# A hybrid decoder layer on eight cores: late weights asked for before a wait, memory norms placed later, and another order inside each attention head

## The chip, the cores and the metric

The kernel runs on all eight cores of one Trainium2 chip. Each core computes 128 of the 1,024 output tokens; every core holds its own window of 1,024 tokens of the input and runs the same program, with nothing exchanged between cores. The time is the device time of the slowest core in microseconds. Engines are named as in the profile: PE is TensorE (PEld its weight loads), DVE VectorE, ACT ScalarE, POOL GpSimd, SP SyncE.

## What is computed

One decoder layer in float32, with three sublayers. The first runs two token mixers on the same input projection: differential attention (8 heads, two softmax maps each) and an RWKV-7 recurrence (16 heads of 64), which are gated, merged and projected. The second is cross-attention into 256 memory tokens, which are layer-normed first. The third is a SwiGLU network.

```python
proj = x @ w_in[l]                     # q|k|v of the attention, r|k|v and low-rank columns, two gates
p = softmax(q k^T * scale + bias);  attn = p[:, :, 0] - lam * p[:, :, 1];  o = rms_norm(attn @ v)
state = state * w_t + sa * b_t + v_t * k_t          # the recurrence, one step per token
mixed = sigmoid(gate_a) * y_da + sigmoid(gate_b) * y_rw
x = layer_norm(ALPHA * x + mixed @ w_mix_out[l])
m = layer_norm(mem);  ck, cv = split(m @ w_ckv[l])  # the memory's norms
x = layer_norm(ALPHA * x + cross_attention(x, ck, cv) @ w_co[l])
x = layer_norm(ALPHA * x + (silu(gate) * up) @ w_ffn_out[l])
```

## The kernel before

Three stages follow each other, with a barrier of all engines between them (line 167): `attention_stage`, `recurrence_stage`, `own_stage`.

Matrices are multiplied as three products of fp32r parts, high times high, high times low and low times high (`product`, lines 257 to 259). A weight tile of 512 KB is an item of `Split`: SP (or ACT) loads it into a raw slot, ACT casts the high part (line 238), DVE subtracts to get the low part (line 244), and PE waits for that low part. `Split.load` waits for the low part of the item that had the raw slot before.

**Attention.** For each head h, PE computes the scores (line 441, four products of 512 columns over 64 rows: two maps c, two halves of the keys), turns the output of the head before (449), projects the keys of head h+1 in two halves and then its queries (`project`), waits for the combined map on DVE (639), turns it (455), waits for ACT's copies of the turned map (549) and multiplies with the values (463). After the last head's scores `low_rank` projects the low-rank columns and two blocks of gate columns in place of keys and queries. At the end ACT stores the last output, loads the sigmoid table (559) and takes a tanh (561), and the barrier follows.

**Recurrence.** A loop over groups n = -1 to 31, four per pair of heads. Each engine works through a group in a written order of nine slots; PE fills the slots with projections for the next pair. In groups 27 to 30 there is no next pair, and the slots hold the late products: the two gates and the attention's projection, 24 items of `LATE`, each one product over 128 rows of weights with 1,024 columns. They take the late slots 0 to 25, counted from the third slot of group 27; nine slots make a group.

Every second group needs the inverses of 16 by 16 blocks, numbered k (k = n // 2 for group n). SP carries them: `gather(k)` writes maps to memory (810) and reads them back as blocks (815); POOL inverts them (`substitute`, 1854 to 1857); `scatter(k)` writes the result (820) after waiting for POOL (819) and reads it back in two layouts (825, 830); POOL expands them (1869, 1874), and `join16` of group 2k on PE (1080) waits for that. All of it stands in one queue on SP with the weight loads. LATE items 2 to 4 and 12 to 17 are asked for by ACT, 5 to 11 and 18 to 23 by SP; the loop `for n in range(-1, GROUPS - 2, 2)` in SP's block sets where. `window_free` waits until the input window is no longer read, as the late items' raw slots and the memory rows lie over it.

The memory rows (`key_rows`, 1 MB, line 858) are normed in the late slots 2 to 6: statistics and normalization on DVE (1630 to 1637), the logarithm and exponential on ACT (1372, 1373). They are turned by PE in the late slots 28 and 31 (975).

## Time and profile before

| what | us |
|---|---|
| median of 3 runs | 1155.61 |
| lowest and highest of them | 1147.05 and 1212.06 |
| the profiled execution, slowest core's device time | 1148.01 |
| its span on core 1, the slowest | 1146.2 |
| spans of the eight cores | 1130.8 to 1146.2 |

The span runs from the first to the last instruction of one core; the profiled execution's own time is 1.8 us more. PE is busy for 1026.4 us of it, DVE for 607.9, ACT for 503.8, POOL for 259.3. Attention fills the first 301.6 us, the recurrence the stretch to 888.7 us, the rest is `own_stage`. The recurrence's groups 27 to 31 begin at about 774, 811, 834, 853 and 874 us.

### The profile page before, as it was taken

To read this page: it belongs to the slowest core of one execution; us is meant where nothing else is said; L and a number is where in the kernel's file an instruction comes from. 1 tells how busy PE (TensorE), PEld (TensorE's weight loads), DVE (VectorE), ACT (ScalarE), POOL (GpSimd) and SP (SyncE) were. 2 spreads that over 40 slices of the span, in tenths; PEclk is the share of its full clock that TensorE was granted. 3 is DMA by queue.
4 is the path that set the end of the run, shared out by engine and by line. 5 is a ranking of instruction groups with operands and counts; after the bars stand their busy time and mean duration, and the time that the engine had idled before them with its cause. 6 is when DMAs were issued, how large, how long until landed. Compare 5 with 4: busy or idle time off the path is not lost. (4 is left out here: it accounts for less than half of the span.)

```text
span 1146.2 us, 29749 instructions; the slowest of 8 cores (1130.8 to 1146.2 us)
## 1 busy us (share of the span) xinstructions
PE 1026.4 (90%) x11208; PEld 781.5 (68%) x11208; DVE 607.9 (53%) x978; ACT 503.8 (44%) x781; POOL 259.3 (23%) x689
## 2 busy tenths in 40 slices
PE   5999999999599999999999999995795989879995
PEld 4876787877477767677767676774574767657773
DVE  2312345455155545555555555463762566568886
ACT  3211133333363535353535453442542655547773
POOL 1000100000004555455554545452510100000000
PEclk9999899999799999999999999998796989989998
DMA  8611312120233121222222222226481767649991
GB/s 195 177 37 38 79 37 74 38 55 1 56 99 87 38 45 40 44 42 44 37 44 42 44 42 43 43 41 203 155 262 40 261 213 259 207 122 310 309 348 50
DMA packets 147786, 123.35 MB, mean 108 GB/s; under 512 B 71216, under 2 KB 120128, under 8 KB 147648
## 3 DMA queue, kind: packets, MB, share of 16 engines
q1 hardware_dynamic: 144240, 109.99, 34.6%
q0 software_dynamic: 2112, 6.75, 2.4%
q10 hardware_dynamic: 1296, 4.72, 1.2%
q8 instruction: 93, 1.52, 0.5%
q14 instruction: 45, 0.37, 0.1%
HBM read 114.61 MB, written 6.83 MB: 106 GB/s over the span
## 5 line engine op out<-in xcount | busy, mean ns | idle before, releaser
L257 PE MATMUL PS<-x_high,high 128*128 128x512 f32 (+2 forms) x544 | 217.9, 400 | 6.7 <-DVE low L244 6.6
L259 PE MATMUL PS<-x_high,low 128*128 128x512 f32 (+2 forms) x544 | 199.0, 366 | 0.0
L258 PE MATMUL PS<-x_low,high 128*128 128x512 f32 (+2 forms) x544 | 198.6, 365 | 0.0
L244 DVE TENSOR_TENSOR low<-late_raw,high 128x1024 fp32r<-128x1024 f32 (+1 forms) x113 | 134.7, 1201 | 48.3 <-ACT high L238 46.4
L238 ACT CAST high<-late_raw 128x1024 fp32r<-128x1024 f32 (+1 forms) x113 | 116.1, 1034 | 68.3 <-PE PS L259 50.5
L244 DVE TENSOR_TENSOR low<-raw,high 128x1024 fp32r<-128x1024 f32 x53 | 65.4, 1235 | 121.6 <-ACT high L238 121.5
L257 PEld LDWEIGHTS PS<-x_high,high 128*128 128x128 f32 x544 | 103.5, 190 | 34.7 <-issue 13.0
L1854 POOL TENSOR_TENSOR substitution_term<-blocks_inverted,blocks 64x15 f32<-64x15 f32 (+7 forms) x240 | 87.2, 363 | 125.8 <-DMA blocks<-maps_out 93.4
L259 PEld LDWEIGHTS PS<-x_high,low 128*128 128x128 f32 x544 | 103.6, 190 | 17.3
L258 PEld LDWEIGHTS PS<-x_low,high 128*128 128x128 f32 x544 | 104.0, 191 | 10.3 <-issue 0.5
L1856 POOL TENSOR_TENSOR blocks_inverted<-blocks_inverted,substitution_term 64x15 f32<-64x15 f32 (+7 forms) x240 | 86.8, 362 | 34.7 <-POOL substitution_term L1854 0.4
L238 ACT CAST high<-raw 128x1024 fp32r<-128x1024 f32 x53 | 55.7, 1051 | 70.3 <-PE PS L259 51.2
L257 PE MATMUL PS<-high,turned_high 128*128 128x512 f32 (+1 forms) x160 | 65.0, 406 | 9.2 <-DVE low L244 5.6
L257 PE MATMUL PS<-high,x_high 128*128 128x512 f32 x128 | 52.9, 413 | 15.3 <-DVE low L244 12.9
L258 PE MATMUL PS<-low,turned_high 128*128 128x512 f32 (+1 forms) x160 | 62.3, 389 | 0.0
L259 PE MATMUL PS<-high,turned_low 128*128 128x512 f32 (+1 forms) x160 | 62.2, 389 | 0.0
L1732 DVE TENSOR_TENSOR joined<-PS,const_sb 128x256 f32<-128x256 f32 x64 | 27.1, 423 | 61.3 <-PE PS L1080 50.9
L1869 POOL TENSOR_TENSOR turned_inverse<-inverse_blocks_by_head,const_sb 128x128 f32<-128x128 f32 x64 | 28.1, 460 | 130.6 <-DMA inverse_blocks_by_chunk<-blocks_back 130.6
L1727 DVE TENSOR_SCALAR state<-PS,chunk_end_decay 128x64 f32<-128x64 f32 x120 | 33.6, 280 | 41.3 <-PE PS L1215 40.0
L258 PE MATMUL PS<-low,x_high 128*128 128x512 f32 x128 | 51.8, 405 | 0.0
L259 PE MATMUL PS<-high,x_low 128*128 128x512 f32 x128 | 51.7, 404 | 0.0
L257 PEld LDWEIGHTS PS<-high,turned_high 128*128 128x128 f32 x160 | 30.9, 193 | 23.6 <-issue 17.8
(298 smaller groups left out, 1955.4 us busy)
## 6 DMA issues: line engine op xcount, KB each, us to landing
raw<-in_w_in SPq DMA_DIRECT2D x53, 512.0 KB, 5.1
late_raw<-in_w_ffn_in SPq DMA_DIRECT2D x31, 512.0 KB, 8.2
late_raw<-in_w_ffn_out SPq DMA_DIRECT2D x16, 512.0 KB, 8.8
late_raw<-in_w_ckv SPq DMA_DIRECT2D x14, 512.0 KB, 12.7
more_raw<-in_w_ffn_in SPq DMA_DIRECT2D x9, 512.0 KB, 6.6
raw<-in_xT SPq DMA_DIRECT2D x8, 512.0 KB, 9.1
maps_out<-update_maps SPq DMA_DIRECT2D x32, 128.0 KB, 4.2
late_raw<-in_w_co SPq DMA_DIRECT2D x8, 512.0 KB, 5.4
```

The costliest lines, as they stand in the source:

```text
L238: self.nc.scalar.copy(self.parts(n)[0], self.view(self.raw, self.raw_of[n], shape)).then_inc(self.hi_out, 1)
L244: self.nc.vector.tensor_tensor(low, self.view(self.raw, self.raw_of[n], shape), high, ALU.subtract).then_inc(self.lo_out, 1)
L257: mm(out, left[0], right[0], start=start, stop=False)
L258: mm(out, left[0], right[1], start=False, stop=False)
L259: return mm(out, left[1], right[0], start=False, stop=stop)
L1727: v.tensor_scalar(H[:, (c + 1) % 4, :], PS[:, STATE + cc, l * CHUNK:(l + 1) * CHUNK], chunk_end[:, i % 2, c:c + 1], None, ALU.mult).then_i ...
L1732: return v.tensor_tensor(dst, quads(both(bank, 0, P)), m.half(which).unsqueeze(1).unsqueeze(1).to_broadcast([P, 2, 2, CHUNK]), ALU.mult)
L1854: chain.link(nc.gpsimd.tensor_tensor(part, inv[:, 0:c, j:j + 1].to_broadcast([CHUNK, c, n]), lt[:, j:j + 1, c:BLOCK].to_broadcast([CHUNK, ...
L1856: chain.link(nc.gpsimd.tensor_tensor(inv[:, 0:c, c:BLOCK], inv[:, 0:c, c:BLOCK], part, ALU.add))
L1869: nc.gpsimd.tensor_tensor(TH16[:, n % 2, cc, :, :].rearrange("p l (b i) -> p l b i", i=BLOCK), src.unsqueeze(2).to_broadcast([P, 2, NB, BL ...
```

## The change

It has three parts. (1) SP's loop: the wait for the window and the loads of LATE items 5 to 7 move from after `scatter(14)` to before it; items 8 to 11 and the memory rows come right behind `scatter(14)`, ahead of `gather(15)`; items 18 to 23 come before `scatter(15)` instead of behind it. (2) The memory's norms move from the late slots 2 to 6 to the slots 20 to 24 on DVE and ACT, with a table load at slot 18, and the table load at the start of `own_stage` goes. (3) In the attention the order on PE becomes: scores, keys of the next head in two halves with the turned output between them, the turned maps, the queries of the next head, the product with the values. The scores go by halves, with the two maps next to each other. Queries use another PSUM bank; gate block 0 takes the queries' place after the last head, gate block 1 follows the last product with the values, and the table load and the tanh come ahead of storing the last output.

```diff
-            def low_rank():
-
-                split.ready(pe, at["lora"])
-                pe.wait_ge(k_out, DA_HEADS)
-                for half in range(2):
-                    last = channels(at["lora"], PS[:, half, :], slice(half * HALF, (half + 1) * HALF))
-                last.then_inc(split.used, 1)
-                pe.wait_ge(exped, 2 * DA_HEADS)
-                for j in range(2):
-                    split.ready(pe, at["gate", j])
-                    channels(at["gate", j], PS[:, 5 + j, 0:2 * P], slice(S - 2 * P, S)).then_inc(split.used, 1)
-
-            def project(h):
-                split.ready(pe, at["K", h])
-                if h:
-                    pe.wait_ge(k_out, h)
-                for half in range(2):
-                    last = channels(at["K", h], PS[:, half, :], slice(half * HALF, (half + 1) * HALF))
-                last.then_inc(split.used, 1)
+            def project_gate(j):
+
+                split.ready(pe, at["gate", j])
+                channels(at["gate", j], PS[:, 5 + j, 0:2 * P], slice(S - 2 * P, S)).then_inc(split.used, 1)
+
+            def project_keys(key, half):
+
+                split.ready(pe, at[key])
+                last = channels(at[key], PS[:, half, :], slice(half * HALF, (half + 1) * HALF))
+                if half:
+                    last.then_inc(split.used, 1)
+
+            def project_query(h):
                 split.ready(pe, at["Q", h])
-                if h >= 2:
-                    pe.wait_ge(out_stored, h - 1)
-                channels(at["Q", h], PS[:, 2, 0:OWN], slice(OWN0, S)).then_inc(split.used, 1)
+                channels(at["Q", h], PS[:, 5 if h else 2, 0:OWN], slice(OWN0, S)).then_inc(split.used, 1)
 
             def score(h):
                 pe.wait_ge(k_out, h + 1)
                 pe.wait_ge(q_out, h + 1)
                 if h:
-                    pe.wait_ge(exped, 2 * h)
                     pe.wait_ge(turned_out, 2 * h)
                 else:
                     pe.wait_ge(bias_out, 4)
-                for c in range(2):
-                    rows = slice(DA_HD * c, DA_HD * c + DA_HD)
-                    for half in range(2):
+                for half in range(2):
+                    for c in range(2):
+                        rows = slice(DA_HD * c, DA_HD * c + DA_HD)
                         last = mm(PS[:, 4 + 2 * c + half, :], qT[rows, h % 2, :],
                                   kT[rows, h % 2, half * HALF:(half + 1) * HALF], start=True, stop=True)
-                    last.then_inc(scores, 1)
+                        if half:
+                            last.then_inc(scores, 1)
...
-            def attend(h):
+            def turn_maps(h):
                 pe.wait_ge(combined, h + 1)
                 for r in range(2):
                     for t in range(4):
                         last = turn(PS[:, 3 + r, t * P:(t + 1) * P], attn[:, (4 * r + t) * P:(4 * r + t + 1) * P],
                                     m.c(C_IDENT))
                     last.then_inc(turned, 1)
+
+            def attend(h):
+                if h:
+                    pe.wait_ge(out_stored, h)
                 for t in range(NT):
                     if t % 4 == 0:
                         pe.wait_ge(turned_out, 2 * h + t // 4 + 1)
-                    if t == 0:
-                        pe.wait_ge(q_out, min(h + 2, DA_HEADS))
                     last = mm(PS[:, 2, P:2 * P], attnT[:, t * P:(t + 1) * P], vtok[:, t, h * P:(h + 1) * P],
                               start=t == 0, stop=t == NT - 1)
                 last.then_inc(out_mm, 1)
 
-            project(0)
+            for half in range(2):
+                project_keys(("K", 0), half)
+            project_query(0)
             pe.wait_ge(const_in, 16)
             pe.wait_ge(grid_in, 16)
             for h in range(DA_HEADS):
@@ -474,13 +470,18 @@
                     last.then_inc(flip_mm, 1)
             for h in range(DA_HEADS):
                 score(h)
-                if h:
-                    turn_output(h - 1)
+                pe.wait_ge(k_out, h + 1)
+                for half in range(2):
+                    project_keys(("K", h + 1) if h + 1 < DA_HEADS else "lora", half)
+                    if h and half == 0:
+                        turn_output(h - 1)
+                turn_maps(h)
                 if h + 1 < DA_HEADS:
-                    project(h + 1)
+                    project_query(h + 1)
                 else:
-                    low_rank()
+                    project_gate(0)
                 attend(h)
+            project_gate(1)
...
             for h in range(DA_HEADS):
-                if h:
-                    store_output(h - 1)
                 for c in range(2):
                     act.wait_ge(maxed, 2 * h + c + 1)
                     act.wait_ge(combined, h)
                     a.activation(prob[:, c, :], PS[:, 4 + 2 * c:6 + 2 * c, :].rearrange("p b n -> p (b n)"), ACT.Exp,
                                  bias=nmax[:, c:c + 1], accum_out=lsum[:, c:c + 1]).then_inc(exped, 1)
+                if h:
+                    store_output(h - 1)
...
+                if h == DA_HEADS - 1:
+                    shift_gate(0, "mu_gate")
                 act.wait_ge(out_mm, h + 1)
...
-            store_output(DA_HEADS - 1)
             a.preload_act_table_set("sigmoid_and_others")
             act.wait_ge(lora_mixed, 1)
             a.activation(lora[0:LORA, :], lora[0:LORA, :], ACT.Tanh)
+            shift_gate(1, "mu_gate2")
+            store_output(DA_HEADS - 1)
...
+            def mix_gate(j, name):
+
+                dve.wait_ge(lora_prev, j + 2)
+                v.scalar_tensor_tensor(out=m.gate_lora[:, j, :], in0=PS[:, 5 + j, P:2 * P], scalar=m.kept(name),
+                                       in1=gprev[:, j, :], op0=ALU.mult, op1=ALU.add).then_inc(lora_mixed, 1)
...
-                v.tensor_scalar(qT[:, h % 2, :], PS[:, 2, 0:OWN], DA_HD ** -0.5, None, ALU.mult).then_inc(q_out, 1)
+                v.tensor_scalar(qT[:, h % 2, :], PS[:, 5 if h else 2, 0:OWN], DA_HD ** -0.5, None, ALU.mult).then_inc(q_out, 1)
...
+                if h == DA_HEADS - 1:
+                    mix_gate(0, "mu_gate")
...
+            mix_gate(1, "mu_gate2")
...
-                    else:
-                        window_free()
-                        load_late(AHEAD, AHEAD + 3)
-                        sp.dma_start(mem[:, :, :], d["mem"][0].rearrange("(t p) n -> p t n", p=P)).then_inc(mem_in, 16)
                 elif i + 1 < PAIRS:
                     split.load(sp, at["V", i + 1])
                 elif i + 1 == PAIRS:
                     load_late(1, 2)
                 if maps_in(n) is not None:
                     gather(maps_in(n))
-                if i == PAIRS and n % G == G - 1:
-                    load_late(AHEAD + 3, PRIMED)
+                if n == GROUPS - G - 3:
+                    window_free()
+                    load_late(AHEAD, AHEAD + 3)
                 if n % G == 1 and i + 1 < PAIRS:
                     load_up(i + 1)
+                if i == PAIRS and n % G == G - 1:
+                    load_late(PRIMED + BY_ACT, len(LATE))
                 if maps_in(n) is not None:
                     scatter(maps_in(n))
-            load_late(PRIMED + BY_ACT, len(LATE))
+                if n == GROUPS - G - 3:
+                    load_late(AHEAD + 3, PRIMED)
+                    sp.dma_start(mem[:, :, :], d["mem"][0].rearrange("(t p) n -> p t n", p=P)).then_inc(mem_in, 16)
             weights.prefetch(sp)
...
-                if slot in (3, 5):
-                    t = (slot - 3) // 2
+                if slot in (21, 23):
+                    t = (slot - 21) // 2
...
+                elif slot == 18:
+                    a.preload_act_table_set("natural_log_exp_and_others")
...
-                if slot == 2:
+                if slot == 20:
                     dve.wait_ge(mem_in, 16)
...
-                elif slot == 4:
+                elif slot == 22:
...
-                elif slot == 6:
+                elif slot == 24:
...
-            a.preload_act_table_set("natural_log_exp_and_others")
```

SP's queue around the move, from the second of the last late loads of the loop on. `maps_out`, `blocks`, `blocks_back` and the two `inverse_blocks` are the transfers of gather and scatter; before:

```order
L231 DMA raw<-in_w_in 128x1024
L810 DMA maps_out<-update_maps 64x8x64 x2
L815 DMA blocks<-maps_out 64x16x16
L820 DMA blocks_back<-blocks_inverted 64x2x256
L825 DMA inverse_blocks_by_head<-blocks_back 128x8x16
L830 DMA inverse_blocks_by_chunk<-blocks_back 64x8x16 x2
L231 DMA late_raw<-in_w_in 128x1024 x3
L858 DMA key_rows<-in_mem 128x2x1024
L810 DMA maps_out<-update_maps 64x8x64 x2
L815 DMA blocks<-maps_out 64x16x16
L231 DMA late_raw<-in_w_in 128x1024 x4
L820 DMA blocks_back<-blocks_inverted 64x2x256
```

and now:

```order
L231 DMA raw<-in_w_in 128x1024
L821 DMA maps_out<-update_maps 64x8x64 x2
L826 DMA blocks<-maps_out 64x16x16
L231 DMA late_raw<-in_w_in 128x1024 x3
L831 DMA blocks_back<-blocks_inverted 64x2x256
L836 DMA inverse_blocks_by_head<-blocks_back 128x8x16
L841 DMA inverse_blocks_by_chunk<-blocks_back 64x8x16 x2
L231 DMA late_raw<-in_w_in 128x1024 x4
L883 DMA key_rows<-in_mem 128x2x1024
L821 DMA maps_out<-update_maps 64x8x64 x2
L826 DMA blocks<-maps_out 64x16x16
L231 DMA late_raw<-in_w_da_proj 128x1024 x6
```

Three loads now stand ahead of the last scatter but one, four more and the memory rows ahead of the last gather, and the six of the attention's projection ahead of the last scatter.

PE's queue in one head, between the queries' or keys' products and the next head's; before, from the last product of the queries on:

```order
L259 MATMUL PS<-x_high,low 128x128
L455 MATMUL PS<-const_sb,own_receptance 128x128 x8
L463 MATMUL PS<-v_tokens,attn_turned 128x128 x8
L441 MATMUL PS<-keys,queries 128x512 x4
L449 MATMUL PS<-const_sb,out_normed 128x128
L257 MATMUL PS<-x_high,high 128x512
```

and now, from the last product of the keys to the first of the queries, and from the last of the queries on:

```order
L259 MATMUL PS<-x_high,low 128x512
L447 MATMUL PS<-const_sb,own_receptance 128x128 x8
L257 MATMUL PS<-x_high,high 128x128
...
L259 MATMUL PS<-x_high,low 128x128
L457 MATMUL PS<-v_tokens,attn_turned 128x128 x8
L432 MATMUL PS<-keys,queries 128x512 x4
L257 MATMUL PS<-x_high,high 128x512
```

The 24 products of the queries stand between the turned maps and the product that needs their copies.

## Rows read from the trace of the kernel before

**Rows 1.** The page's head: the span and the slowest core.

```profile
span 1146.2 us, 29749 instructions; the slowest of 8 cores (1130.8 to 1146.2 us)
```

**Rows 2.** What PE waited for: us in total, times, longest us.

```profile
PE PS L257 <- DVE low L244: 42.7, 15, 14.8
PE PS L1080 <- POOL inverse L1874: 6.3, 4, 2.3
PE PS L463 <- ACT attn_turned L549: 4.5, 8, 0.6
```

**Rows 3.** Timeline of PE, one head: start, us, instructions, idle before and releaser.

```profile
210.86 1.06 PE L455 MATMUL PS<-const_sb,own_receptance 128*128 128x128 f32 x8
212.47 2.02 PE L463 MATMUL PS<-v_tokens,attn_turned 128*128 128x128 f32 x16 [0.55 <-ACT attn_turned L549]
214.42 1.99 PE L441 MATMUL PS<-keys,queries 64*128 64x512 f32 x8
...
230.32 1.06 PE L455 MATMUL PS<-const_sb,own_receptance 128*128 128x128 f32 x8
```

**Rows 4.** Timeline of ACT and DVE in that head and the next.

```profile
211.63 1.07 ACT L549 COPY attn_turned<-PS 128x512 f32<-128x512 f32 x2 [1.13 <-PE PS L455]
...
224.73 1.28 DVE L639 SCALAR_TENSOR_TENSOR own_receptance<-prob,attn_small 128x1024 f32<-128x1024 f32 x1 [0.17 <-DVE prob L636]
```

**Rows 5.** Timeline of ACT, DVE, PE and POOL in the same stretch.

```profile
774.43 1.34 ACTq L231 DMA_DIRECT2D late_raw<-in_w_in  x3
...
796.89 1.04 ACT L238 CAST high<-late_raw 128x1024 fp32r<-128x1024 f32 x1 [9.35 <-DMA late_raw<-in_w_in]
...
802.94 1.29 DVE L1630 BATCH_NORM_STATS2 mem_stats<-key_rows 128x6 f32<-128x512 f32 x2 [15.60 <-DMA key_rows<-in_mem]
...
805.81 0.77 PE L257 MATMUL PS<-high,own_x_high 128*128 128x512 f32 x1 [14.78 <-DVE low L244]
...
793.97 0.86 POOL L1869 TENSOR_TENSOR turned_inverse<-inverse_blocks_by_head,const_sb 128x128 f32<-128x128 f32 x2 [14.70 <-DMA inverse_blocks_by_chunk<-blocks_back]
...
837.86 0.87 POOL L1869 TENSOR_TENSOR turned_inverse<-inverse_blocks_by_head,const_sb 128x128 f32<-128x128 f32 x2 [9.73 <-DMA inverse_blocks_by_chunk<-blocks_back]
```

**Rows 6.** Timeline of SP's queue in groups 27 and 28.

```profile
779.34 0.57 SPq L820 DMA_DIRECT2D blocks_back<-blocks_inverted  x1
...
785.48 5.61 SPq L231 DMA_DIRECT2D late_raw<-in_w_in  x3
...
792.41 1.73 SPq L810 DMA_DIRECT2D maps_out<-update_maps  x2
...
828.20 0.58 SPq L820 DMA_DIRECT2D blocks_back<-blocks_inverted  x1
```

**Rows 7.** PE's groups by shape, 286.3 to 292 us: busy, mean ns, idle.

```profile
L257 PE MATMUL PS<-x_high,high 128*128 128x256 f32 x16 | 4.5, 283 | 0.0
```

**Rows 8.** Timeline of PE and ACT at the attention's end.

```profile
297.59 0.30 PE L449 MATMUL PS<-const_sb,out_normed 128*128 128x128 f32 x1 [1.98 <-DVE out_normed L652]
298.29 1.28 ACT L559 ACT_TABLE_LOAD   x1
301.62 2.08 PE L894 MATMUL PS<-lora,lora_up 64*128 64x512 f32 x4 [3.73 <-PEq L167]
```

**Rows 9.** Timeline of PE: two products over different row halves, 512 columns each.

```profile
363.96 1.13 PE L894 MATMUL PS<-lora,lora_up 64*128 64x512 f32 x4 [1.23 <-DVE own_receptance L1625]
```

**Rows 10.** DVE's statistics on the memory rows, and how long late loads took to land.

```profile
L1630 DVE BATCH_NORM_STATS2 mem_stats<-key_rows x4: 676/686/696, 802.9 to 809.4; 128x6 f32<-128x512 f32 x4
...
DMA to landing us min/median/max: 5.1/10.7/16.1
```

**Rows 11.** Stretches: PE, PEld, DVE, ACT, POOL busy, PEclk, DMA share, GB/s.

```profile
805.80:811.20 5.40, 5.39 (x13) 3.78 (x14) 4.26 (x8) 3.23 (x5) 2.25 (x8) 0.50 0.85 196
811.20:833.80 22.60, 20.28 (x271) 15.16 (x270) 15.23 (x21) 13.78 (x18) 13.64 (x24) 0.91 0.39 149
833.80:852.90 19.10, 18.11 (x263) 13.82 (x262) 12.46 (x18) 10.52 (x14) 3.37 (x8) 1.00 0.86 249
```

More of the change, by code:

```diff
@@ L512, in shift_low_rank, with shift_gate @@
                              scale=m.col("mu_lora")).then_inc(lora_prev, 1)
-                for j, name in enumerate(("mu_gate", "mu_gate2")):
-                    split.wait_used(act, at["gate", j])
-                    a.activation(gprev[:, j, :], PS[:, 5 + j, P - 1:2 * P - 1], ACT.Identity,
-                                 scale=m.col(name)).then_inc(lora_prev, 1)
+            def shift_gate(j, name):
+                split.wait_used(act, at["gate", j])
+                a.activation(gprev[:, j, :], PS[:, 5 + j, P - 1:2 * P - 1], ACT.Identity,
+                             scale=m.col(name)).then_inc(lora_prev, 1)
             def take_keys(h):
```

4 lines of the change are left out of this document (removed).

## The prediction, made before the changed kernel ran

> **What bounds the kernel now.** I read the page's head first: the slowest core spans 1146.2 us, the fastest 1130.8 [rows 1]. Then PE's waits [rows 2], since PE is busy nine tenths of the span: of its idle time 42.7 us are waits for low parts of weights, one of them alone 14.8 us; 4.5 us are eight waits for ACT's copies of the turned maps, one per head; 6.3 us are waits for POOL's expanded inverses, which shows that the chain PE, SP, POOL, SP, POOL is close to binding all along the recurrence. The change works on the first two and moves the third.
>
> In a head, PE turns the maps (1.06 us), sits 0.55 us until ACT has copied them, and multiplies with the values; then come the scores [rows 3]. ACT's two copies take 1.07 us from 211.63 [rows 4]: with nothing between, they cannot be hidden.
>
> The large wait is at 791.0 to 805.8 [rows 5]. SP was held by its wait for the inverted blocks k=14 until 779.34, then carried those blocks and asked for items 5 to 7 only at 785.48 [rows 6]. The first landed for ACT's cast at 796.89. DVE could have made its low part at 798, but stood in its own queue before the memory's statistics, waiting 15.60 us for the memory rows, until 802.94. So two causes overlap in one wait: the late request reaches to about 799, the memory rows reach on to 805.8. The change takes both away.
>
> **The attention, costed.** Sum: 4.5 + 2.8 + 0.4, that is 7.7 us less.
>
> - The queries' 24 products of 128 columns now stand between the turned maps and the product with the values. They outlast the copies (1.1 us), so the eight waits, 4.5 us, go. What could be late next is the combined map, now wanted before the queries: it is ready 11.6 us after the scores' start (224.73 + 1.28 against 214.42 [rows 3, 4]), while PE comes to it 13.1 us after that start (230.32 less 214.42 [rows 3], less the queries, whose 24 shorter products can't take more than the 2.8 us of a gate block below). 1.5 us to spare, so no new wait.
> - Gate block 1 now runs after the last product with the values. Both gate blocks are 48 products of 256 columns in the 5.65 us up to 292 [rows 7], 2.8 us each. This block now lies under ACT's root and DVE's normalization, for which PE waits 1.98 us [rows 8], and under the table load. 2.8 us leave the path.
> - From the last product with the values (295.6 us) to the next stage's first product it takes 6.0 us: PE's wait, ACT storing, a table load of 1.28 us, a tanh, the barrier [rows 8]. Now load and tanh start at once, but the gate's shift, its mix and the store follow: I count 5.6 us. Gain 0.4, between -0.5 and 2.
> - The scores' new order: I take nothing. Eight instructions last 1.99 us [rows 3], two per product, 0.5 us a product, though the third product already changes from map 0 (rows 0 to 63) to map 1 (rows 64 to 127). Two products of 512 columns over different halves, one right behind the other, take 1.13 us with four instructions [rows 9]: the same pace. Neighbours on different rows did not run beside each other. If they did, each head would lose half of the scores, about 0.9 us, 7 us in all; the later first map costs nothing, as DVE still normalizes the old output then.
> - The Trainium skill, page "TensorE: Matmul & The Clock Gate", section "Part 3: Packing small matmuls", says that matmuls in different row groups run concurrently. By it the scores would give those 7 us.
>
> **The late weights, costed.** Sum: 14.8 + 2.7 + 1.0 - 0.5 - 2.5 - 1.5, that is 14.0 us less.
>
> - The wait goes: 14.8 us. Items 5 to 7 are asked for at about 774.4, when ACT asks for 2 to 4 [rows 5], instead of 785.5. Three more loads then share the engines with ACT's; late loads took 5.1 to 16.1 us to land, 10.7 at the median [rows 10], so item 5 lands by about 785 and PE wants it at 791.
> - After that wait PE ran at half clock (0.50 of 2.4 GHz, its level of 1.2 GHz) for 5.4 us [rows 11]: that work takes half, 2.7 us less.
> - In the next 22.6 us the clock is 0.91: about 2 us lost. I take half of it, 1.0, since a short idle may remain.
> - The memory's norms are 4 x 0.69 us of statistics on DVE [rows 10] and two passes over 1,024 columns, for which the nearest row is 1.28 us each [rows 4]: at most 5.3 us. They leave group 28, where DVE is busy 15.2 of 22.6 us, and enter group 29, where it has 12.5 of 19.1 [rows 11]. It fits, but items' low parts stand behind: 0.5 us net, between -2 and 3. The memory rows are asked for 50 us ahead, so their wait is gone. ACT's table load at slot 18 is hidden by its idle half; the one taken out of `own_stage` stood beside PE's first products, so it gives nothing.
> - What is late next: the inverses for group 28. POOL's expansion waited 14.7 us, until 793.97 [rows 5], and needs two pairs of operations, 1.7 us, so group 28 can start at 795.6. PE would be through group 27 at 793.8 (791.0 plus two items, 2.8 us). But the scatter's first transfer, at 779.34 [rows 6], now stands behind three loads. I put the wait at 2.5 us; ends 0 and 10.
> - The same for group 30. `gather(15)` was issued at 792.41 and POOL's result was there at 828.20 [rows 6], expanded from 837.86 on [rows 5]; join16 can start at 839.5. Four loads and the memory rows now stand in front instead of three and the memory rows, but the earlier three are done. PE would reach group 30 at about 838, from 852.9 before. Price 1.5 us; ends 0 and 7.
> - Items 18 to 23 ahead of `scatter(15)`: the last of these loads waits for item 13's low part, at about 810, while the scatter has nothing to send before 823 or so. No cost, and 13 us to spare.
> - The Trainium skill, page "DMA: Bandwidth & Descriptors", section "Queues, rings and completion order", says that SP's transfers share one ring per DMA engine and are consumed in ring order. That speaks against the change: the blocks queue behind weights. The diagonal blocks' slow landing under load (POOL's 14.7 us) agrees.
>
> Both parts lie on PE's path, and the stages behind follow PE and only shift. The slowest core may then be another, whose wait was shorter. From 21.7 I take 21: 1148.0 - 21 = **1127 us**, 1.8% less. The profiled execution (1148.0) lies 0.7% below the median of the runs shown (1155.6), between that and the lowest (1147.1).
>
> **The rivals.**
>
> - *Row halves run side by side.* For it: halves of 64 rows leave the other half of the array free, if a product uses only its own. Against it: the pace of both rows that show it [rows 3, 9]. It gives 7 us more, 1120. The page on TensorE cited above states that rule. Chance 0.10.
> - *The inverses bind.* For it: POOL waits are there all along [rows 2], and both scatter and gather get weights in front. With 8 us at group 28 and 5 at group 30 in place of 2.5 and 1.5, it gives 1127 + 9 = 1136. Chance 0.22.
> - *The attention's wait moves.* The combined map or the queries' copy is late and PE waits 0.5 us again in each head: 1131. Against it: the 1.5 us to spare. Chance 0.08.
> - *The request is not earlier.* `window_free` waits for the last values' projection and the two copies of the own tokens. ACT, behind the same condition, asked at 774.43 [rows 5]. Should SP get through only at 780, item 5 comes at 791 and part of the wait stays; 6 us of the 14.8 return: 1133. Chance 0.06.
> - *Slower.* SP's small transfers behind the weights each take the worst time of a late load, 16.1 us [rows 10]. From 779.34: blocks written at 795.4, read back at 813.2 with issue time, group 28 at 815, 4 us later than before. SP asks for four loads and the memory after 797, gathers from 802; maps land at 818, blocks at 835; POOL's inversion (I put it at 20 of the 35.8 us between gather and result [rows 6]) ends at 855, and as before 11.3 us pass to join16: group 30 at 866 against 852.9. 13 us lost, 7.7 gained: 1153. It decides for slower once group 30 starts later than 860.6 by the old clock. Against it: with the median of 10.7 us for each, the same count ends at 850. Chance 0.04.
>
> The forecast has 0.50.
>
> **From the cases to the numbers.** The forecast's own spread, from the ends above, is 1119 to 1135. 0.9 of the chance lies in cases from 1120 to 1136; with their spreads and the level of the runs, up to 0.7% above the profile, the range is 1114 to 1143. A measurement of this kernel tells about 2% from no change; 2% off 1148 is 1125. The forecast lies just above it: 0.4 of its chance counts as faster, with the first rival and a small share of the others for a median that stands above the profiled run: 0.42 faster, 0.54 within 2%, 0.04 slower.
>
> **What would show it.** Right: no wait of PE for ACT's copies in the heads; head periods of 18.9 us; the eight score instructions still at 2 us; the next stage's first product 7 to 8 us earlier; no wait above 3 us for a low part in group 27 and a clock of 1.00 there and in group 28; group 28 at 15 us and group 30 at 14 us before their old places, less the attention's part. Wrong: waits of join16 for POOL above 5 us in groups 28 or 30; PE waiting for the combined map; a score block of 1.1 us; DVE's norms followed by PE waits for low parts in group 29; a longer last stage, which would mean that the time comes back in the stream of the last weights.

## The result, and the profile after

The changed kernel takes 1131.68 us at the median of four runs (1129.48 to 1136.08); the kernel before, over its four runs, 1154.83. In some executions the cores of one die or of both show a lower granted clock and take some per cent longer, whatever the kernel; the ratios leave these executions out. The ratio is 0.987, with a 95% interval of 0.983 to 0.991: 1.3% faster, inside the 2% within which a measurement of this kernel counts as no change. The slowest core's span falls from 1146.2 to 1134.3 us, the mean over the eight cores from 1138.1 to 1127.3.

The page's head, and what PE waited for (us in total, times, longest us), of the changed kernel on its slowest core, 3:

```profile
span 1134.3 us, 29743 instructions; the slowest of 8 cores (1118.0 to 1134.3 us)
...
PE PS L257 <- DVE low L244: 26.7, 14, 12.2
...
PE PS L1092 <- POOL inverse L1888: 22.5, 5, 10.3
```

Beside [rows 2]: the waits for ACT's turned maps are gone, those for low parts fell from 42.7 to 26.7 us, and those for POOL's inverses rose from 6.3 to 22.5. (The 12.2 us are the kernel's first weight, the 10.3 us the wait at group 28. Core 3 is the core with the longest wait there; core 1 was it before.) Where the time went is told by the stages, each from the start of one group of PE's instructions to the start of the next, in us, as the mean of the eight cores of the profiled execution (the last stage up to PE's last instruction):

| | first scores to the recurrence's first product | on to group 0 | groups 0 to 26 | 27 | 28 | 29 | 30 | 31 | last stage |
|---|---|---|---|---|---|---|---|---|---|
| before | 165.7 | 74.4 | 398.0 | 34.4 | 22.6 | 18.9 | 14.8 | 19.2 | 246.4 |
| after | 154.7 | 75.2 | 398.0 | 25.6 | 23.1 | 23.9 | 17.0 | 19.2 | 245.9 |

The attention gives 11.1 us, 3.4 more than forecast. The late weights, forecast at 14.0, give 8.9 in group 27 and lose 7.7 in groups 28 to 30: 1.2 us are left. (The wait before a group's first product, the `join16`, counts in the group before. Group 31 began at 869.3 us on core 1 of the kernel before, not at 874.)

**The attention.** PE's timeline of one head, core 3:

```profile
207.61 2.00 PE L457 MATMUL PS<-v_tokens,attn_turned 128*128 128x128 f32 x16
209.54 1.99 PE L432 MATMUL PS<-keys,queries 64*128 64x512 f32 x8
217.05 0.27 PE L441 MATMUL PS<-const_sb,out_normed 128*128 128x128 f32 x1
222.63 1.03 PE L447 MATMUL PS<-const_sb,own_receptance 128*128 128x128 f32 x8
226.13 2.00 PE L457 MATMUL PS<-v_tokens,attn_turned 128*128 128x128 f32 x16
```

The period is 18.52 us (226.13 less 207.61) against 19.46 [rows 3], and no idle time is left in it. The turned output stands between the halves of the keys' projection, 7.5 us behind the scores' start. At the stage's end (PE and ACT, the same core) the tanh's table is loaded 4.1 us before the next stage's first product, and not on its path as at 298.29 in [rows 8]:

```profile
285.12 1.28 ACT L563 ACT_TABLE_LOAD   x1
...
286.62 0.27 PE L441 MATMUL PS<-const_sb,out_normed 128*128 128x128 f32 x1
...
289.20 1.13 PE L906 MATMUL PS<-lora,lora_up 64*128 64x512 f32 x4 [2.32 <-PEq L167]
```

That product also runs at 1.13 us for four instructions, where it took 2.08 after a wait of 3.73 [rows 8].

**The late weights.** SP's queue on core 3, first of the kernel before:

```profile
773.20 0.57 SPq L820 DMA_DIRECT2D blocks_back<-blocks_inverted  x1
776.05 0.37 SPq L825 DMA_DIRECT2D inverse_blocks_by_head<-blocks_back  x1
...
780.90 1.32 SPq L810 DMA_DIRECT2D maps_out<-update_maps  x2
793.12 0.59 SPq L815 DMA_DIRECT2D blocks<-maps_out  x1
```

and of the changed kernel:

```profile
764.65 1.29 SPq L231 DMA_DIRECT2D late_raw<-in_w_in  x3
769.54 0.58 SPq L831 DMA_DIRECT2D blocks_back<-blocks_inverted  x1
779.73 0.38 SPq L836 DMA_DIRECT2D inverse_blocks_by_head<-blocks_back  x1
780.16 3.55 SPq L841 DMA_DIRECT2D inverse_blocks_by_chunk<-blocks_back  x2
783.75 5.70 SPq L231 DMA_DIRECT2D late_raw<-in_w_in  x4
789.49 0.52 SPq L883 DMA_DIRECT2D key_rows<-in_mem  x1
790.11 5.84 SPq L821 DMA_DIRECT2D maps_out<-update_maps  x2
806.72 0.59 SPq L826 DMA_DIRECT2D blocks<-maps_out  x1
```

The request is as early as meant. The blocks k=14 pay for it: they are written from 769.54, read back only from 779.73, and POOL can expand them at 796.59. The maps k=15 follow four loads and the memory rows and are in at 806.7, 16.6 us after the request (12.2 before). At the mean of the cores SyncE asks for them 21.3 us after the start of group 27, where it was 15.2, and the second has landed 16.9 us later, where it was 12.0. Timeline of POOL and PE there:

```profile
796.59 0.86 POOL L1883 TENSOR_TENSOR turned_inverse<-inverse_blocks_by_head,const_sb 128x128 f32<-128x128 f32 x2 [27.13 <-DMA inverse_blocks_by_chunk<-blocks_back]
...
798.63 0.70 PE L1092 MATMUL PS<-turned_inverse,update_maps 64*64 64x64 f32 x16 [10.31 <-POOL inverse L1888]
...
842.92 0.71 PE L1092 MATMUL PS<-turned_inverse,update_maps 64*64 64x64 f32 x16 [4.43 <-POOL inverse L1888]
...
844.15 0.63 PE L258 MATMUL PS<-low,attn_high 128*128 128x512 f32 x1
```

10.31 us is the worst of the cores at group 28; the others show 0 to 4.2, the mean is 3.3. At group 30 every core waits 4.2 to 6.6 us, mean 5.0, and pays again: the windows of groups 27 to 30 of core 0 (PE, PEld, DVE, ACT, POOL busy, PEclk, DMA share, GB/s) show the clock at 0.65 in group 30, which then lasts 18.1 us against 14.2 before. (At the mean of the cores the granted clock in group 30 is 0.75, where it was 0.99.)

```profile
762.40:785.90 23.50, 18.67 (x317) 14.29 (x317) 14.46 (x25) 10.62 (x15) 6.11 (x17) 1.00 0.85 287
785.90:806.80 20.90, 20.13 (x270) 15.10 (x270) 12.47 (x18) 13.86 (x18) 6.13 (x13) 0.92 0.83 270
806.80:830.90 24.10, 18.09 (x259) 13.71 (x258) 17.21 (x26) 12.42 (x19) 14.57 (x30) 0.98 0.28 71
830.90:849.00 18.10, 14.65 (x253) 11.93 (x254) 5.85 (x12) 5.97 (x13) 1.24 (x3) 0.65 0.69 264
```

### The profile page after: what moved, and what is told of

It reads as the page before. It is cut to its first block and busy times, and to the rows that moved or that the text cites. A ratio compares the mean times of both kernels' runs of the same rounds, so it can differ in the third digit from the quotient of the medians.

```text
span 1134.3 us, 29743 instructions; the slowest of 8 cores (1118.0 to 1134.3 us)
## 1 busy us (share of the span) xinstructions
PE 1022.4 (90%) x11208; PEld 780.6 (69%) x11208; DVE 609.2 (54%) x978; ACT 501.6 (44%) x781; POOL 262.3 (23%) x689
## 5 line engine op out<-in xcount | busy, mean ns | idle before, releaser
L257 PE MATMUL PS<-x_high,high 128*128 128x512 f32 (+2 forms) x544 | 220.3, 405 | 5.6 <-DVE low L244 5.6
L1868 POOL TENSOR_TENSOR substitution_term<-blocks_inverted,blocks 64x15 f32<-64x15 f32 (+7 forms) x240 | 89.8, 374 | 133.0 <-DMA blocks<-maps_out 100.6
L257 PE MATMUL PS<-high,x_high 128*128 128x512 f32 x128 | 52.1, 407 | 15.1 <-DVE low L244 12.8
## 6 DMA issues: line engine op xcount, KB each, us to landing
late_raw<-in_w_ffn_in SPq DMA_DIRECT2D x31, 512.0 KB, 11.1
```

The source lines that it names most:

```text
L257: mm(out, left[0], right[0], start=start, stop=False)
L1868: chain.link(nc.gpsimd.tensor_tensor(part, inv[:, 0:c, j:j + 1].to_broadcast([CHUNK, c, n]), lt[:, j:j + 1, c:BLOCK].to_broadcast([CHUNK, ...
```

## The experiments

The theory after the two traces: the attention is worth 11 us through hidden waits and hidden ends of instructions; the late weights exchange one wait for others, because the small transfers of the blocks share what carries the weights. Stage lengths below are means over the eight cores of one profiled execution, read as in the table above. Runs that share a part agree there to about 1 us: groups 27 to 30 take 90.7 and 90.1 us in the two runs with the old late part, 88.5 to 89.6 in the four with the changed one. Not so groups 0 to 26, whose code no run changes: they take 398.0 us in the kernels before and after and 391.3 to 396.2 in all later runs. So mean spans of different runs can't be compared to better than some 7 us, and the stages and the ratios, each against the kernel before on its own chip, decide.

**The two parts apart.** `attn_only` has only the hunks in `attention_stage`, `late_only` only the others.

> The kernel before with the attention's part of the change alone. My theory after the two traces: the attention gives practically the whole gain. Stage from the first scores to the recurrence's first product 154.7 us (mean of the cores; 165.75 before), the recurrence as before: group 27 at 34.4 us, group 28 at 22.6, group 30 at 14.7. Time about 11 us below the kernel before. By the prediction's own sum (7.7 us for the attention, 14 for the weights) it would be 7.7 us below, and most of the gain would be missing.

> The kernel before with the late weights' part alone (SyncE's order and the memory's norms at slots 20 to 24). Theory: the wait in group 27 goes (group 27 about 25.5 us, 8.9 less), and comes back as waits of the doubling's first products for GpSimd's inverses in groups 28 and 30 and as half clock: groups 28 to 30 together 8 us longer; net -1 us, within 3 us of the kernel before. The prediction's sum says 14 us less.

`attn_only`: attention 154.4 us, 11.3 less than before; groups 27 to 30 together 90.1 (90.7 before). `late_only`: attention 165.5, groups 27 to 30 25.6, 23.1, 23.3 and 16.6, together 88.5; its time is 0.9997 of the kernel before (interval 0.994 to 1.005). `attn_only` has no ratio that can be used (median 1150.55, its fastest execution 1132.18), so its verdict rests on the stages. The parts add up, 11.3 and 2.2 us against the 12.3 of both: the attention is nearly all of the gain.

**Are the scores' order and the queries' place what gives it?** `old_scores` loops over the maps outside and the halves inside:

```
-                for half in range(2):
-                    for c in range(2):
-                        rows = slice(DA_HD * c, DA_HD * c + DA_HD)
+                for c in range(2):
+                    rows = slice(DA_HD * c, DA_HD * c + DA_HD)
+                    for half in range(2):
```

> The changed kernel with the score products in the old order, map by map. By the prediction the order is worth nothing: eight instructions in 1.99 us in both, the stage from the first scores to the recurrence's first product 154.7 us within 0.3. If neighbouring products on different row halves ran side by side, the old order would be about 7 us slower here.

PE's timeline of `old_scores`, core 3, two heads:

```profile
205.10 1.99 PE L432 MATMUL PS<-keys,queries 64*128 64x512 f32 x8
...
223.63 1.99 PE L432 MATMUL PS<-keys,queries 64*128 64x512 f32 x8
```

The same 1.99 us and the same period of 18.53; the stage takes 154.5 us. Neighbouring products on different row halves do not run beside each other here, in either order, and the order is worth nothing. By the rule of the Trainium skill, page "TensorE: Matmul & The Clock Gate", section "Part 3: Packing small matmuls", cited in the prediction, it would have been 7 us; for these fp32 products of 64 rows the measurement decides.

`values_at_once` puts the queries back behind the product with the values:

```
-                if h + 1 < DA_HEADS:
-                    project_query(h + 1)
-                else:
-                    project_gate(0)
                 attend(h)
+                if h + 1 < DA_HEADS:
+                    project_query(h + 1)
+                else:
+                    project_gate(0)
```

> The changed kernel with the product with the values right behind the turned maps again, and the next queries (gate block 0 in the last head) behind it. The prediction: the queries' products are what hides ScalarE's two copies, so PE waits about 0.55 us per head for them again (4.5 us in all), and the scores now also wait for VectorE's copy of the queries (about 0.5 us each in seven heads). Stage from the first scores to the recurrence's first product 159 to 163 us against 154.7. Rival (the gain comes from elsewhere): it stays within 1 us of 154.7.

Measured: 181.0 us for the stage, 26 more than the changed kernel, where 4 to 8 were expected; the direction was right, the size far off. The whole kernel takes 1.011 of the kernel before (1.008 to 1.014). What PE waited for in it (total, times, longest), and its timeline:

```profile
PE PS L457 <- ACT attn_turned L552: 13.9, 8, 1.9
...
PE PS L432 <- DVE queries L627: 7.4, 8, 2.4
```

```profile
217.16 1.03 PE L447 MATMUL PS<-const_sb,own_receptance 128*128 128x128 f32 x8
...
220.05 2.02 PE L457 MATMUL PS<-v_tokens,attn_turned 128*128 128x128 f32 x16 [1.86 <-ACT attn_turned L552]
...
225.42 3.68 PE L432 MATMUL PS<-keys,queries 64*128 64x512 f32 x8 [0.72 <-DVE queries L627]
```

The wait is 1.86 us, not 0.55: ACT casts a weight (1.05 us from 218.37) ahead of its copies, which the changed kernel hides under the queries. And after the two waits the scores of some heads run at half clock (granted clock 0.67 from 224.0 to 229.2 us), 3.68 us for 1.99: such heads last 23.0 us, the others 21.35, against 18.52. The queries' place keeps these waits away. The run loses more than the change had gained, 26 us for 11, so it doesn't measure the gain's size; that is read from the head's period. The 3.5 us at the stage's end are read from the two traces alone, no run takes them apart.

**What holds the blocks up?** `act_asks_3`: ScalarE asks for items 5 to 7, behind its 2 to 4 (`for t in range(FIRST, AHEAD + 3)`), and SyncE does not (`load_late(AHEAD, AHEAD + 3)` is out). `act_asks_7`: ScalarE asks for all ten items 2 to 11 at once (`range(FIRST, PRIMED)`), SyncE for the memory rows behind `gather(15)`.

> The changed kernel, but ScalarE asks for items 5 to 7 (behind 2 to 4), not SyncE, whose queue then holds nothing ahead of the first blocks' transfers of k=14. Theory (order in SyncE's ring): the transfers of the inverted blocks k=14 land in about 3 us as before instead of 10.1, 4.6 and 11.0; the wait for the expanded inverses at group 28 (10.3 us on core 3, 2 to 4 on the others) goes below 2 us on every core; group 30's wait stays at 4 to 6 us. Core 3 gains some 8 us, others 2 to 4. Rival (the sixteen DMA engines are shared, whichever ring asks): the transfers stay at 8 to 11 us and nothing changes.

> The changed kernel, but ScalarE asks for all ten items 2 to 11 in the order in which PE wants them, and SyncE asks for the memory rows only behind the gathering of the blocks k=15, ahead of items 18 to 23. Theory of ring order: both waits for inverses (groups 28 and 30) go below 2 us, the clock in groups 28 to 31 is 0.95 or more, and groups 27 to 30 together take 8 to 12 us less than in the changed kernel (89.5 us, mean of the cores); time about 1122. Rival (shared engines): the same transfers are slow under ten loads in a row and the gain is under 2 us. A third possibility: the memory rows come too late for VectorE at slot 20 and PE waits for low parts in group 29 or 30.

The first is a miss of my theory. With the loads on ACT's queue the write of the blocks k=14 still takes 6.8 us to land (mean of the cores; 7.6 in the changed kernel, 3.5 before), and the wait at group 28 is 3.0 us (3.3). With ten loads asked for it is 8.8 us to land and 6.3 us of wait, and ACT, which needs 4.9 to 7.6 us to ask for them, makes PE wait 2.7 to 5.4 us for its tokens (4.0 at the mean). The expected 8 to 12 us became 1.3. So not the order in one ring holds the blocks up, but how many weights are in flight.

The traces of all fourteen kernels, eight cores each, bear this out. Counted are the loads of 512 KB asked for but not landed when SyncE issues the write of the blocks k=14, beside the time to the write's landing in us:

| loads in flight | all on ScalarE's queue: cores, landing | some on SyncE's queue: cores, landing |
|---|---|---|
| 0 to 2 | 24, 2.7 | 0 |
| 3 | 19, 4.9 | 2, 3.6 |
| 4 | 9, 6.2 | 15, 5.8 |
| 5 | 7, 7.4 | 0 |
| 6 | 5, 8.6 | 23, 8.7 |
| 7 to 9 | 8, 8.9 | 0 |

With six in flight the write takes as long with nothing of weights ahead of it in its own queue as with some; above six it hardly grows. The same section of the Trainium skill that the prediction cited (page "DMA: Bandwidth & Descriptors", section "Queues, rings and completion order") also says that each DMA engine takes turns between the queues that have work; that loads of the other queue slow the write agrees with this, and speaks against ring order as the cause. Why the delay is the same from either queue no run shows. `act_asks_7` did remove the wait at group 30 on all cores but one (0.3 us there) and brought group 29 to 18.8 us: there SyncE asked for the maps k=15 12 us before group 28, where it was 4 in the changed kernel, and they landed 12.0 us later instead of 16.9. Its third possibility came too, in part: in group 30 PE waits 1.7 us for a low part.

`mem_later` moves only the memory rows' request behind `gather(15)`:

```
                 if n == GROUPS - G - 3:
                     load_late(AHEAD + 3, PRIMED)
-                    sp.dma_start(mem[:, :, :], ...).then_inc(mem_in, 16)
```

> The changed kernel, with only the memory rows' request moved behind the gathering of the blocks k=15. Theory: the 1 MB of rows is what stands ahead of that gathering; the wait for inverses at group 30 (4.2 to 6.6 us on every core) goes to under 2 us and group 29 from 23.9 to about 20 us; groups 27 and 28 stay as in the changed kernel. Rival: the four loads ahead of it do as much harm, and the wait stays above 3 us.

The wait at group 30 falls from 5.0 to 3.2 us, group 29 from 23.9 to 22.1: the rival's number. Each of the two maps' transfers still needs 12.4 us to land (15.1 in the changed kernel, 10.5 before), behind and beside the four loads.

**The old wait, taken apart.** `norms_only` has SyncE's order of before and the norms of the change.

> The kernel before with the memory's norms alone moved to slots 20 to 24, SyncE's order as it was. The prediction read the 14.8 us wait in group 27 as two causes that overlap: the late request reaches to about 799, the memory rows on to 805.8. By that reading this takes about 7 us out of group 27 (34.4 to about 27.5) and puts nothing back (groups 28 to 30 within 2 us). Rival: the loads themselves land late, behind the memory rows, and group 27 stays above 31 us.

Group 27 takes 26.5 us, 7.9 less than before, as the prediction's two causes have it. But group 28 takes 32.9, 10.3 more, and there the expectation missed. SP, ACT, DVE and PE on core 3:

```profile
791.50 1.83 SPq L810 DMA_DIRECT2D maps_out<-update_maps  x2
...
808.89 0.59 SPq L815 DMA_DIRECT2D blocks<-maps_out  x1
809.53 2.33 SPq L231 DMA_DIRECT2D late_raw<-in_w_in  x4
...
814.85 1.04 ACT L238 CAST high<-late_raw 128x1024 fp32r<-128x1024 f32 x1 [11.79 <-DMA late_raw<-in_w_in]
...
815.99 1.22 DVE L244 TENSOR_TENSOR low<-late_raw,high 128x1024 fp32r<-128x1024 f32 x1 [10.47 <-ACT high L238]
817.13 0.42 DVE L1734 TENSOR_TENSOR joined<-PS,const_sb 128x256 f32<-128x256 f32 x1
...
817.70 0.70 PE L1089 MATMUL PS<-joined,inverse 64*64 64x64 f32 x16 [10.88 <-DVE joined L1734]
```

SyncE waits 16 us for the maps to land before it asks for items 8 to 11, DVE stands before item 8's low part, and the joined maps that PE needs stand behind it: 8.1 to 13.2 us of PE's time, 10.5 at the mean. In the kernel before, SyncE stood at the same place for 12 us, and PE's wait for the low part in group 27, 11.9 us at the mean, hid it. So taking away the one wait brought out another of nearly its size.

**Can both be had?** `blocks_first` asks in another order:

```
-                if n == GROUPS - G - 3:
-                    window_free()
-                    load_late(AHEAD, AHEAD + 3)
...
                 if n == GROUPS - G - 3:
-                    load_late(AHEAD + 3, PRIMED)
+                    window_free()
+                    load_late(AHEAD + 1, PRIMED)
```

with items 2 to 5 on ScalarE and the memory rows behind `gather(15)`.

> The changed kernel with its requests in the order of need: ScalarE asks for items 2 to 5 at once, SyncE first carries the inverted blocks k=14, then asks for items 6 to 11, gathers the blocks k=15, and asks for the memory rows only then. Theory (what counts is how much weight traffic is in flight while the small transfers run, whichever ring carries it): the transfers of k=14 land in 3 to 5 us each, the wait for inverses at group 28 is under 2 us on most cores, at group 30 under 2 us; group 27 takes 22 to 23 us, group 28 21, group 29 19, group 30 14 to 16: groups 27 to 30 together 78 to 80 us against 89.5 in the changed kernel, time about 1122 where the changed kernel has 1132. Rival: items 6 and 7 now come too late and PE waits for their low parts in group 27 for 3 to 6 us, so that the gain is under half of this.

The wait at group 28 is gone on every core, but the rival's wait for low parts in group 27 is there on every core too, 1.5 to 10.5 us, 5.1 at the mean (7.86 us on core 3 for item 6's low part: ScalarE had asked for items 12 to 14 at 764.85 to 768.22, ahead of 6 to 11), and at group 30 3.8 us stay. Groups 27 to 30: 88.7 us, no better than the change.

`in_order_N` then lets ScalarE alone ask, in the order of need, N items ahead:

```
-                if PRIMED <= t + PRIMED - 2 < PRIMED + BY_ACT:
-                    split.load(act, at[LATE[t + PRIMED - 2]])
+                if t + 6 < PRIMED + BY_ACT:
+                    split.load(act, at[LATE[t + 6]])
...
-                        for t in range(FIRST, AHEAD):
+                        for t in range(FIRST, 6):
```

SyncE keeps the blocks, the memory rows behind `gather(15)`, and items 18 to 23.

> The same with ScalarE eight items ahead (2 to 7 at once). Theory: two more loads are in flight when the blocks k=14 are carried, whose transfers take 4 to 7 us; the wait at group 28 is 0 to 3 us; groups 27 to 30 together 79 to 84 us. If the rival for six ahead holds, this one is the better of the two.

> The changed kernel, with ScalarE asking for items 2 to 5 at once and then for one more item with each late step, always six ahead of the one that PE works on, up to item 17; SyncE carries only the blocks, and asks for the memory rows behind the gathering of k=15. The traces of the runs so far show ScalarE asking for items 12 to 14 before items 6 to 11 are in, and engines full for 20 us. Theory (total traffic in flight and its order decide): the transfers of k=14 land in 2.5 to 5 us, those of the gathering of k=15 in 5 to 9, no wait above 2 us in group 27, none above 2 us for inverses at groups 28 and 30; groups 27 to 30 together 77 to 81 us against 89.5 in the changed kernel; time 1120 to 1124. Rival (six ahead is too little, the loads land late one by one): waits for low parts of 1 to 2 us with each item and groups 27 to 30 at 88 us or more.

> As the run six ahead, but five ahead (ScalarE asks for 2 to 4 at once, as before and after). Groups 27 to 30 took 86.4 us with eight ahead and 84.6 with six. Theory (weights in flight delay the blocks k=14): group 27, 29.6 and 27.1 us there, falls again to about 25, through shorter waits for inverses at group 28, and groups 27 to 30 take 82 to 83 us; time about 1123. Rival (five are too few under load): PE waits for low parts in group 27 or 28 and the sum is back at 85 us or more.

| | weights in flight at the write | blocks k=14, write to landing | PE's wait at 28 | at 30 | groups 27 to 30 | groups 0 to 26 | mean span | ratio to before (95%) |
|---|---|---|---|---|---|---|---|---|
| before | 1.9 | 3.5 | 0 | 0 | 90.7 | 398.0 | 1138.1 | 1 |
| after | 5.0 | 7.6 | 3.3 | 5.0 | 89.5 | 398.0 | 1127.3 | 0.987 (0.983 to 0.991) |
| act_asks_3 | 4.6 | 6.8 | 3.0 | 5.3 | 89.0 | 395.0 | 1123.3 | none |
| act_asks_7 | 8.1 | 8.8 | 6.3 | 0 | 88.2 | 394.6 | 1127.2 | 0.989 (0.981 to 0.997) |
| in_order_8 | 5.3 | 7.7 | 6.7 | 0.1 | 86.4 | 395.0 | 1120.6 | 0.985 (0.982 to 0.989) |
| in_order_6 | 3.9 | 5.7 | 6.5 | 0 | 84.6 | 394.1 | 1116.5 | 0.983 (0.981 to 0.985) |
| in_order_5 | 2.8 | 4.5 | 2.6 | 0 | 82.5 | 391.3 | 1113.7 | 0.986 (0.980 to 0.993) |

The landing time follows the number of loads in flight: 8.8 us with 8.1 of them at the mean, 7.7, 5.7 and 4.5 with 5.3, 3.9 and 2.8 (ten, six, four and three were asked for in a row, and some had landed when the write came). Of the 13.6 us by which the mean span of `in_order_5` lies under the changed kernel's, groups 27 to 30 make 7.0; 6.7 are groups 0 to 26, which the change of order doesn't touch. The direction is the theory's, the sizes were too hopeful: with six ahead the landing takes 5.7 us (2.5 to 5 expected) and 6.5 us of wait stay at group 28 (under 2 expected), with eight 7.7 us (4 to 7) and 6.7 (0 to 3), since the reads behind the write are slow too: from the write to the landing of the last read it is 18.2 us with six ahead, 17.0 in the changed kernel, 12.9 with five ahead. The sums missed by 3.6 and 2.4 us; for five ahead 82.5 us is what was expected, with group 27 at 22.7. At group 30 next to no wait is left. With eight, six and five ahead PE waits 1.6 to 1.7 us for a low part in group 30, which the changed kernel doesn't. And five ahead pays in group 29, which takes 23.0 us for the 19.6 with six: PE waits 3.9 us there, for low parts, DVE's turned inverses and joined maps, where it was 1.1. So the rival for five is there in part, one group later than expected. SP's queue with five ahead, core 2, the best of its cores:

```profile
763.58 0.37 SPq L836 DMA_DIRECT2D inverse_blocks_by_head<-blocks_back  x1
...
765.88 1.78 SPq L821 DMA_DIRECT2D maps_out<-update_maps  x2
773.20 0.59 SPq L826 DMA_DIRECT2D blocks<-maps_out  x1
```

Read back 2.45 us after the write at 761.13 (6.5 on this core in the changed kernel); the maps in after 7.3 us instead of 17.8. The means of the cores are 4.6 instead of 7.6 us, and 11.0 instead of 16.9. Six ahead has the best ratio (median 1124.82 us), five ahead the shortest stages (median 1126.05, in runs that scatter more); their intervals overlap, so which is better stays open. Both medians are below the changed kernel's, though each comes from another comparison; six ahead's whole interval lies under the changed kernel's ratio of 0.987, but the two intervals overlap, so that it is faster than the changed kernel is likely and not shown by the times alone. What the stages show is the 4.9 and 7.0 us in groups 27 to 30.

## Why the prediction came out as it did

The time forecast (1127, range 1114 to 1143) held 1131.7, and within 2% was the likeliest outcome. Its sum did not hold: it had 7.7 + 14.0 = 21.7 us, and the stages have 11.1 + 1.2 = 12.3, the slowest core's span 11.9, the mean span 10.7. By its own signs it was wrong in the second part: it named waits of `join16` above 5 us, and core 3 has 10.3 us at group 28, three cores have 5.3 to 6.6 at group 30.

- **ACT's copies under the queries**, 4.5 us: right in kind, too small. From the turned maps' start to the next work PE took 1.61 us a head before [rows 3] and takes 0.79 now: 0.82, of which 0.55 is the wait and 0.27 the end of the last turned block, which the queries hide too. Eight heads: 6.6 us. From the scores' start to the next work it is 1.91 us instead of 2.05, which makes the rest of a period's 0.94 and another 1.0 us in all.
- **The combined map, 1.5 us to spare**: right. It is ready at 221.12 us on core 3 and PE comes to it at 222.63; PE waits for it in no head.
- **Gate block 1**, 2.8 us: right. The 5.75 us of gates ahead of the last product with the values became 2.96.
- **The tail**, 0.4 (up to 2): from the end of that product to the next stage's first it was 6.0 us and is 5.3, so 0.7. The turned output comes 0.7 us later than before, behind the gate block, but from there to the next stage 4.03 us [rows 8] became 2.58: I had counted shift, mix and store one after another, and the store runs beside the mix.
- **The scores' order**, nothing: right, by `old_scores`.
- **The 14.8 us wait**: it goes, and the clock in group 27 is 1.00 on core 0. But the term was mis-sized for all cores but two: before, it was 9.0 to 14.9 us, mean 11.9. I had read the slowest core, one of the two with the longest wait. That is 2.9 us of the forecast.
- **Half clock after it**, 2.7: PE's busy time in group 27 fell from 21.1 to 19.1 us at the mean, so 2.0. But waits of 1.7 us for DVE's turned inverses and ACT's inverse, not in the sum, are new there.
- **Wait of group 28 for its inverses**, 2.5 (0 to 10): 3.3 at the mean, 0 to 10.3. Right.
- **Wait of group 30**, 1.5 (0 to 7): 5.0 on the mean, and then half clock (products of 512 columns last 0.63 us at its start on core 3, not 0.39), and group 30 lasts 2.3 us longer. This is the step that failed: I took the three earlier loads as done and the chain as short, while SyncE itself came to the maps k=15 late, 21.3 us after the start of group 27 instead of 15.2, and each transfer took 15.1 us to land instead of 10.5. I had priced no clock loss for the new waits.
- **Clock in group 28**, 1.0 gained: not there. The granted clock is 0.87 at the mean, where it was 0.94, behind the new wait at its start, and PE's busy time rose from 19.7 to 20.8 us: 1.1 lost for 1.0 gained; and PE now waits 1.6 us for DVE's turned inverses (means; 0.9 before).
- **Norms in group 29**, -0.5 (-2 to 3): they cost nothing. Less the wait at its end, group 29 lasts 18.9 us as before.
- **Items 18 to 23 ahead of scatter(15)**: not tried alone, but all three `in_order` runs keep that order and wait at most 0.65 us at group 30.
- **The inverses bind** (8 us at 28, 5 at 30; 1136) was the rival that came closest in group 30; its 8 us were seen on one core.

So two errors of opposite sign, 3.4 us too little for the attention and 13 too much for the weights, left 9 us too much in the sum. The forecast started from a profiled execution, 1148.0; set against the changed kernel's profiled one, 1136.1, it is 9 us low. That it is only 4.7 below the median is owed to the other runs of the changed kernel, 2.5 to 6.6 us below its profiled one, and is luck. (The cases from 1120 to 1136 us have 0.96 of the prediction's chance, not 0.9.)

## What to carry to other kernels

A long wait hides others: before pricing its removal, take each queue that stands still with it and ask when that queue's next job must be done. Prefetch in the order of need and only as far ahead as the need: with five items ahead PE lacked a low part only in groups 29 and 30, 2.6 us in all, and the small transfers on which the next stage hangs landed 3 to 6 us sooner than in the changed kernel. Price a term on the median core, not on the slowest one, and give each new wait of some us its half clock.

## What the runs showed of the hardware

- A 128 KB write of small pieces landed in 2.7 us with up to two loads of 512 KB in flight, in about 6 with four and in 8.7 with six, whichever engine had asked for them (means over 112 cores in 14 traces).
- Asking is slow at times: the two requests of the maps k=15, 128 KB each, held SyncE's queue for 1.6 us before and for 4.6 in the changed kernel (means of the cores). The two of 32 KB behind the blocks k=14 held it for 1.7 us in both, though 3.55 on one core.
- PE started ordinary products 0.24 us before the last of a run of turned blocks had ended (0.79 us after the start of 1.03); the product that waits for the copy of these blocks came 1.61 us after the start.
- With the same two waits of 1.86 and 0.72 us ahead, the scores of `values_at_once` took 3.68 us in one head (granted clock 0.67) and 1.99 in the next.
